# Four weight sums per gate and up tile made by VectorE in place of GpSimd

**Trace summary.** How to read it: one execution, slowest core, us unless ns; L and a number is a source line. 1 busy time by engine, 2 the same in 40 slices (tenths; PEclk the granted TensorE clock), 3 DMA queues, 4 the chain that set the end, 5 groups by cost and what they waited for, 6 DMA issues and landing times. The chain is left out here.

```text
span 3352.6 us, 46566 instructions
## 1 busy us (share of the span) xinstructions
PE 3115.7 (93%) x13945; PEld 2096.0 (63%) x13945; DVE 2376.6 (71%) x3120; ACT 1323.0 (39%) x2278; POOL 894.7 (27%) x789
## 2 busy tenths in 40 slices
PE   6999886899999999999888969999899999999998
PEld 5777663344344344344577748888677777787776
DVE  6111577998989989889446677777888888655565
ACT  5110112565566565565433443333433333332332
POOL 2000100643443444443033423332233333000001
PEclk8999988999999999999889989999999999999999
DMA  3331233979889889899467654333533333655564
GB/s 120 95 88 62 80 86 73 285 253 297 275 286 305 273 285 305 271 301 331 143 203 207 191 152 112 105 98 99 159 84 91 94 95 98 216 181 194 190 210 158
DMA packets 518904, 599.10 MB, mean 179 GB/s; under 512 B 65935, under 2 KB 325103, under 8 KB 517036
## 3 DMA queue, kind: packets, MB, share of 16 engines
q1 hardware_dynamic: 511758, 581.51, 56.1%
q10 hardware_dynamic: 6912, 15.26, 1.4%
q0 software_dynamic: 32, 0.03, 0.0%
HBM read 487.51 MB, written 108.06 MB: 178 GB/s over the span
## 5 line engine op out<-in xcount | busy, mean ns | idle before, releaser
L2732 PE MATMUL tail_bank<-rounded_xw,rounded_wop 128*128 128x512 f32 x2112 | 514.6, 401 | 26.6 <-DVE rounded_xw L2981 13.2
L2732 PEld LDWEIGHTS tail_bank<-rounded_xw,rounded_wop 128*128 128x128 f32 x2112 | 397.4, 190 | 130.3 <-issue 31.9
L1378 POOL TENSOR_TENSOR att_S<-att_S,att_X 128x512 f32<-128x512 f32 (+3 forms) x256 | 345.6, 1350 | 283.5 <-PE att_bank L1667 220.0
L2732 PE MATMUL tail_bank<-gate_xr,rounded_wop 128*128 128x512 f32 x1584 | 379.5, 397 | 6.8 <-DVE gate_work L3075 3.6
L2809 PE MATMUL tail_bank<-rounded_xw,rounded_wop 128*128 128x512 f32 x1488 | 357.3, 396 | 0.0
L2732 PEld LDWEIGHTS tail_bank<-gate_xr,rounded_wop 128*128 128x128 f32 x1584 | 298.6, 189 | 81.1 <-issue 9.2
L1562 DVE TENSOR_TENSOR att_prod<-att_Kr,att_q_wide 128x1024 f32<-128x1024 f32 x256 | 326.1, 1274 | 5.0 <-DMA att_Kr<-in_cache_k_dram 4.7
L2809 PEld LDWEIGHTS tail_bank<-rounded_xw,rounded_wop 128*128 128x128 f32 x1488 | 278.3, 188 | 78.0 <-issue 11.7
L1662 PE MATMUL att_bank<-att_X,att_negtri 128*128 128x512 f32 (+3 forms) x640 | 298.8, 549 | 29.9 <-DVE att_X L1533 29.3
L1567 DVE TENSOR_REDUCE att_z_s<-att_prod 128x16 f32<-128x1024 f32 x256 | 313.3, 1224 | 8.8
L1428 ACT ACTIVATE att_X<-att_bank 128x512 f32<-128x512 f32 (+2 forms) x320 | 170.9, 534 | 257.1 <-PE att_bank L1651 219.3
(11 more groups left out here) (423 smaller groups left out, 5438.7 us busy)
## 6 DMA issues: line engine op xcount, KB each, us to landing
att_Kr<-in_cache_k_dram SPq DMA_DIRECT2D x512, 256.0 KB, 3.8
att_Vr<-in_cache_v_dram SPq DMA_DIRECT2D x488, 256.0 KB, 3.9
hop_dram<-gate_work SPq DMA_DIRECT2D x154, 256.0 KB, 2.5
ffn_xw_raw<-in_w_down_dram SPq DMA_DIRECT2D x109, 256.0 KB, 5.5
ahead_wf<-hop_dram SPq DMA_DIRECT2D x38, 704.0 KB, 4.3
ahead_wf<-in_w_gate_dram SPq DMA_DIRECT2D x44, 512.0 KB
ahead_wf<-in_w_up_dram SPq DMA_DIRECT2D x44, 512.0 KB, 5.4
down_a_far<-hop_dram SPq DMA_DIRECT2D x18, 704.0 KB, 4.2
```

Source lines behind the costliest of these rows:

```text
L1378: pool.tensor_tensor(new[:, r:], old[:, r:], x[:, r:], ALU.add).then_inc(s_part, 1)
L2732: mm = pe.matmul(bank[:, b, :], wop[:, k, w, q], xop(k, x)[:, q], start=(k in (K1, K6, K5) and q == 0 and n == 0), stop=(q == KH - 1 and n ...
```

**Starting point.**

| | before |
|---|---|
| median of the runs | 3358.08 us |
| profiled execution, its span | 3354.21 us, 3352.6 us |
| TensorE matmul busy | 3115.7 us (93%) |
| VectorE busy | 2376.6 us (71%) |
| ScalarE busy | 1323.0 us (39%) |
| GpSimd busy | 894.7 us (27%) |

**Task.**

```python
xn = rmsnorm(x, p['g_pre_ffn'])
gate = xn @ p['w_gate']                  # 1024 x 2816
up = xn @ p['w_up']                      # 1024 x 2816
padded = jnp.concatenate([conv_prev.astype(gate.dtype), gate], axis=1)
cw = p['conv_w']
conv = p['conv_b'] + sum(padded[:, i:i + t] * cw[i] for i in range(CONV_W))
hdn = jax.nn.gelu(conv) * up
x = x + rmsnorm(hdn @ p['w_down'], p['g_post_ffn'])
```

**Change tried.** The bodies of GpSimd's loop over the tiles go. VectorE makes the first three sums of tile g + 2 at the end of tile g, behind the taps and the split of K3, and the fourth sum of tile g + 1 behind its split of K7. The three sums of tile 1 are made ahead of the first tile. The helper that makes the sums is unchanged and gets another engine; the sums of tile 0 stay on GpSimd, in the stage before.

```diff
@@ gpsimd @@
-                def prepare(g, s, h2):
-                    for j in range(2):
-                        pool.wait_ge(w_loaded[j][s], h2 * 16 + 16)
-                    if known(g, FT):
-                        pool.wait_ge(s_made, g - FT + 1)
-                    pool.wait_ge(w_lo, g * OPS - OPS + K5 + 1)
-                    weight_sums(pool, early, s, g, (0, 1, 2))
-                def finish(g, s):
-                    pool.wait_ge(w_lo, g * OPS + K2 + 1)
-                    weight_sums(pool, early, s, g, (3,))
-                def body(g, j, h2):
-                    if not known(g, LASTG - 1):
-                        prepare(g + 1, (j + 1) % 2, h2 + j % 2)
-                        finish(g + 1, (j + 1) % 2)
...
@@ vector @@
+                def prepare(g, s, h2):
+                    for j in range(2):
+                        dve.wait_ge(w_loaded[j][s], h2 * 16 + 16)
+                    if known(g, FT):
+                        dve.wait_ge(s_made, g - FT + 1)
+                    dve.wait_ge(w_lo, g * OPS - OPS + K5 + 1)
+                    weight_sums(dve, early, s, g, (0, 1, 2))
...
                 for k in range(AHEAD):
                     for q in range(KH):
                         split_x(0, k, q)
+                prepare(1, 1, 0)
...
                         if not last:
                             split(g + 1, k, (j + 1) % 2)
+                            if k == K7:
+                                dve.wait_ge(w_lo, g * OPS + OPS + K2 + 1)
+                                weight_sums(dve, early, (j + 1) % 2, g + 1, (3,))
+                            if k == K3 and not known(g, LASTG - 2):
+                                prepare(g + 2, j % 2, h2 + 1)
```

**Predicted.** TensorE was taken to set the pace where the change acts. 3358 us plus 10 to 16 us of first-half stalls plus about 1 us gave 3371 us, range 3360 to 3386; slower had chance 0.75.

**Effect.** The edit hardly moved the run time (+0.3%).

The kernel after takes 3365.78 us (median of 20 runs), the one before 3354.94 us over 20 runs: a ratio of 1.003, 95% interval 1.0023 to 1.0037. It is 0.3% slower, by 10.8 us in the medians. The profiled execution after has a span of 3362.2 us, 9.6 us more than before.

The account below looks back on a forecast made before the run.

Parts of the forecast that it names:

- one link: First half, K6 addition that K7 needs: the three sums ahead of it exceed the slack by 0.5 to 0.8 us.
- the first pass: First half of the tiles: TensorE stalls 0.5 to 0.8 us in each of about 20 tiles, 10 to 16 us.
- The slack: First-half tile: K6 addition ends at 2363.96, K7's first matmul comes at 2365.6, leaving 1.6 us.
- The second pass: Second half: without GpSimd the taps shorten by about as much as the sums add, so nothing is lost.
- The step that failed: Change of token pass, TensorE waiting for the addition: 2 to 5 us of sums, some contention shed, 0 to 3 us more.
- The strongest way to the other side: First half: taps free of GpSimd and gapless sums shorten VectorE's stretch by over 0.8 us; time then about 3355 us.

**Why the prediction was right, and one term of it wrong.**

**The cause.** The forecast was a loss through one link: the three sums delay the addition of product K6, and K7 cannot start without it. That is what happens. In first-pass tiles of the kernel before, this addition ended 6.86 us into the tile and K7 could start at 8.4 us. The sums lie ahead of it and take 2.06 us (the splits around them begin 2.66 us apart and not 0.60), so it ends at 8.92 us and K7 starts at 9.07 us. 20 tiles of the first pass take 406.52 us in place of 392.92 us: 13.6 us, which is more than the whole loss of 9.6 us in the span; the change of pass and the last tile give some back. With the same four sums on VectorE, and the three behind the split of K5 in the first pass, these tiles take 392.92 us again and the kernel 3350.99 us, as the kernel before within the measurement (ratio 0.9983 to 1.0003). With the third sum alone moved behind the addition, ScalarE's split of K6 stays as late as in the change, and a tile takes 19.67 us; with one sum more ahead of it, a tile takes 21.09 us.

**The size.** Forecast were 13 us more in all (3358 to 3371 us, range 3360 to 3386); measured are 10.8 us more, 3365.78 us. For the first pass the forecast had 0.5 to 0.8 us for each of some 20 tiles, 10 to 16 us; measured are 0.68 us a tile on average (0.3 us in three of the first tiles, 0.8 us in sixteen). The sums were sized at 2.1 to 2.4 us from the length of a weight split, 0.64 us, and some 0.1 us for each wait; they take 2.06 us. The slack, put at 1.6 us, was 1.54 us (8.4 less 6.86), less 0.15 us from the end of the addition to the first matmul: 1.39 us. 2.06 less 1.39 is 0.67 us, by which K7 starts late in the tile shown (9.07 and not 8.4 us).

**The second pass.** Predicted was that nothing is lost there, as the taps get free of GpSimd's sums by about as much as VectorE takes on. Two taps took 4.43 us beside GpSimd's sums and take 2.61 us now, and the small copy behind them, 1.26 us, takes 0.16 us. That is 2.92 us less, against 2.06 us of sums: VectorE gains more than it takes on, the addition ends 1.13 us ahead of the sample matmul in place of 0.26 us, and 20 tiles take 424.58 us before and after, to the hundredth. Beside the taps, first before, then after:

```profile
2634.03 2.16 POOL L1754 TENSOR_TENSOR ahead_S<-ahead_S,ahead_wf 128x512 f32<-128x512 f32 x1
2636.27 2.16 POOL L1756 TENSOR_TENSOR ahead_wf<-ahead_wf 128x512 f32<-128x512 f32 x1
2637.20 1.26 DVE L3046 TENSOR_SCALAR ffn_tails<-gate_work 128x2 f32<-128x2 f32 x1
```

```profile
2646.38 0.16 DVE L3030 TENSOR_SCALAR ffn_tails<-gate_work 128x2 f32<-128x2 f32 x1
```

The Trainium skill, page "SBUF — State Buffer", section "SBUF: two separate sides", says that VectorE and GpSimd hold the port pair that they share in turn, each for its whole instruction, if the VectorE operation has two inputs in SBUF (and the GpSimd operation reads SBUF) or runs in a mode that takes both ports. The trace agrees for the taps, which have two such inputs: a pair went from 4.43 to 2.61 us, and a sum of GpSimd's took 2.16 us beside them and 1.29 us alone. Operations with one input were held up too, the copy shown and, in two tiles where a sum of GpSimd's ran at the same time, the first tap (1.87 and 1.86 us in place of 0.81 us); whether they ran in such a mode no row shows.

**The step that failed.** At the change of pass the forecast was 0 to 3 us more: 2 to 5 us of sums that VectorE gets there, less some contention with GpSimd. It got 2.2 us less (63.11 to 60.95 us for two tiles). The forecast weighed VectorE's work against the contention and left out what a split releases: SyncE's queue loads the weights of the next tile once K3 is split, and only behind them the second half of the tokens, on which everything waits there. The two timelines of the tile at the change, first before, then after:

```profile
2376.79 1.07 PE L2746 MATMUL tail_bank<-ahead_wf,ffn_xs 128*32 128x256 f32 x16
...
2378.62 4.44 DVE L3045 SCALAR_TENSOR_TENSOR gate_work<-gate_work,ahead_prm 128x1024 f32<-128x1024 f32 x2
...
2382.99 1.25 DVE L3046 TENSOR_SCALAR ffn_tails<-gate_work 128x2 f32<-128x2 f32 x1
...
2384.16 1.28 DVE L2975 TENSOR_TENSOR rounded_wop<-ahead_wf,rounded_wop 128x512 fp32r<-128x512 f32 x2
2384.92 0.38 SPq L2499 DMA_DIRECT2D ahead_wf<-in_w_gate_dram  x1
...
2386.11 1.65 SPq L2534 DMA_DIRECT2D ffn_stage<-xnT_dram  x2
...
2394.87 0.68 DVE L3072 TENSOR_TENSOR gate_work<-gate_work,tail_bank 128x512 f32<-128x512 f32 x1
```

```profile
2389.97 1.07 PE L2720 MATMUL tail_bank<-ahead_wf,ffn_xs 128*32 128x256 f32 x16
...
2391.82 2.61 DVE L3029 SCALAR_TENSOR_TENSOR gate_work<-gate_work,ahead_prm 128x1024 f32<-128x1024 f32 x2
...
2394.34 0.16 DVE L3030 TENSOR_SCALAR ffn_tails<-gate_work 128x2 f32<-128x2 f32 x1
2394.41 0.69 DVE L2949 TENSOR_TENSOR rounded_wop<-ahead_wf,rounded_wop 128x512 fp32r<-128x512 f32 x1
...
2395.18 0.38 SPq L2499 DMA_DIRECT2D ahead_wf<-in_w_gate_dram  x1
...
2396.37 1.52 SPq L2534 DMA_DIRECT2D ffn_stage<-xnT_dram  x2
...
2405.31 0.68 DVE L3056 TENSOR_TENSOR gate_work<-gate_work,tail_bank 128x512 f32<-128x512 f32 x1
```

The taps and the copy run without GpSimd beside them and take 2.92 us less (4.44 to 2.61 and 1.25 to 0.16 us), K3's split comes earlier by that, and the loads of the tokens are issued 6.40 us after the tile's first sample matmul in place of 9.32; the addition follows at 15.34 us in place of 18.08, as it stands behind splits of these tokens. The sums stand behind K3's split, so they delay no load, and VectorE waits for the tokens after them all the same. The run with the first sum made twice bears this out: with one more sum at this spot the loads are issued after 6.39 us and the addition follows at 14.99 us:

```profile
2412.10 1.07 PE L2720 MATMUL tail_bank<-ahead_wf,ffn_xs 128*32 128x256 f32 x16
...
2418.49 1.60 SPq L2534 DMA_DIRECT2D ffn_stage<-xnT_dram  x2
...
2427.09 0.68 DVE L3058 TENSOR_TENSOR gate_work<-gate_work,tail_bank 128x512 f32<-128x512 f32 x1
```

That the earlier loads make the gain was read from the traces; no run varied their time by itself. In the two runs with sums moved the loads come after 6.40 and 6.39 us too, and the two tiles took 61.81 and 61.43 us.

**What lowers the net.** The last tile took 2.8 us less after. There TensorE waits for VectorE, and VectorE, behind ScalarE, for loads of the down weights; in the runs with sums moved or doubled the same tile took 21.83, 23.74 and 23.18 us. It differs from run to run, and no share of it is put down to the change.

**Why relief gave nothing in the first pass.** The strongest way to the other side was that taps free of GpSimd shorten VectorE's stretch there by over 0.8 us. They did not: in the tile shown a pair takes 2.71 us in both kernels, as GpSimd made its sums at other moments of the tile there. From the kernel before:

```profile
2354.59 1.29 POOL L1754 TENSOR_TENSOR ahead_S<-ahead_S,ahead_wf 128x512 f32<-128x512 f32 x1
...
2355.96 1.61 POOL L1756 TENSOR_TENSOR ahead_wf<-ahead_wf 128x512 f32<-128x512 f32 x1
...
2359.38 2.71 DVE L3045 SCALAR_TENSOR_TENSOR gate_work<-gate_work,ahead_prm 128x1024 f32<-128x1024 f32 x2
...
2367.62 1.67 POOL L1758 TENSOR_TENSOR ahead_wf<-ahead_wf,ahead_S 128x512 f32<-128x512 f32 x1 [10.04 <-DVE rounded_wop L2975]
```

**What to carry to other kernels.**

An engine with a fifth of its time idle (VectorE was busy 769.8 of 950 us in this stage before) can still have no room at a given spot. Before work is moved to it, look for the result of that engine that the bottleneck waits for next, take the slack from the timeline (here 1.5 us) and compare it with the work to be put ahead of it (here 2.06 us). With the three sums elsewhere in the tile, or the third alone behind that result, the first pass took 392.92 and 393.39 us, against 392.92 us before: the same work was free or nearly so. And when an engine is relieved, follow also what its results let the DMA queue issue.

**What was not expected of the hardware.**

VectorE's busy time rose by only 8.2 us, though it took on 172 sums of about 0.69 us, some 118 us. The other 110 us had been VectorE's operations stretched beside GpSimd's: the taps' mean fell from 1721 to 1285 ns, that of the small copies behind them from some 700 to 162 ns, that of the additions for the next stage (line 3018 before, 3001 after) from 881 to 685 ns. Nearly all of that stretching lay off the path: it was busy time in the page, while the twenty tiles of either pass lost nothing by it (392.92 us in the first with GpSimd's sums and with the three sums behind the split of K5, 424.58 us in the second before and after). What it cost, as far as the traces show, stands at the change of pass, where the two tiles took 1.3 to 2.4 us less in the four kernels without GpSimd's sums. The same sum took 1531 to 1871 ns on average on GpSimd, by its line, and 684 to 693 ns on VectorE.
